# A hybrid decoder step on one core: the first weight group woven into the opening, 16-row products in two row bands, diagonal blocks in the small levels, a factor folded into the first down sum

## What was changed

TensorE multiplies ones while it waits for the first rows. The input rows are normalised in halves; the first 6 tiles of 128 features are transposed, and from then on each unit of group 0 is followed by two transposes and by some of the gate's products. ScalarE and VectorE split one weight unit for every two feature tiles, VectorE makes all of `x_lo`, and the load of the gate's weights moves behind the second weight unit. GpSimd builds the masks ahead of its work on the row statistics. The two halves of `z` and of `s2` have their operands on partitions 0 to 15 and 64 to 79. The small levels of the two 128-row chunks are computed as four 32x32 diagonal blocks, and VectorE works on these alone. The factor ALPHA moves from a GpSimd pass into VectorE's first sum of the MLP.

```diff
+X_LEAD = 6
+GATE_AFTER = {1: range(0, 4), 2: range(4, 6), 3: range(6, 8), 4: range(8, 10), 5: range(10, 12), 6: range(12, KT)}
+        a1T = sb("a1T", [BAND + RANK, T])
+        wa2h = sb("wa2h", [BAND + RANK, P])
...
                 for i in range(UNITS):
+                    if i == 2 and before_third is not None:
+                        before_third()
                     load_unit(UNITS * g + i, i % SLOTS, w[bass.ds(row0 + i * UK * P, UK * P), bass.ds(col, GW)])
...
+            def keep_clock(count):
+                for _ in range(count):
+                    nc.tensor.matmul(gbank[2][:, 0:P], ones[:, :], ones[:, :], start=True, stop=True)
+
+            pe.wait_ge(ones_ready, 1)
+            keep_clock(WARM_FIRST)
             pe.wait_ge(ident_ready, 1)
             pe.wait_ge(prow_landed, 16 * 7)
             transpose(gbank[0][:, 0:P_ALL], prow[0:P_ALL, :], P_ALL).then_inc(g_full[0], 1)
-
-
-            for k in range(KT + HF_SLOTS):
-                if k < KT:
-                    n = k % X_BANKS
-                    if X_FIRST[n] + k // X_BANKS > 0:
-                        pe.wait_ge(g_free[n], X_FIRST[n] + k // X_BANKS)
-                    for i, rows in enumerate([P, P, T - 2 * P]):
-                        if k == 0:
...
+            keep_clock(WARM_NEXT)
+            def start_step(unit):
+
+                for k in (UK * unit + X_LEAD, UK * unit + X_LEAD + 1):
+                    if k < KT:
+                        x_transposed(k)
+                for k in GATE_AFTER.get(unit, ()):
+                    gate_rank(k)
+
+            for k in range(X_LEAD):
+                x_transposed(k)
...
+            def block_levels(h, c, entries, use, out):
+
+                pe.wait_ge(g_free[c], g_available(h, c, use))
+                for m, buf in enumerate(entries):
+                    for d in range(DT):
+                        for r in range(0, CHUNK, BLOCK):
+                            cols = slice(c * CHUNK + r, c * CHUNK + r + BLOCK)
+                            ks = QK[:, DT + d, cols] if buf is None else lev[:, buf, d, cols]
+                            qs = QK[:, d, cols] if buf is None else ks
+                            last = nc.tensor.matmul(out(m, r), ks, qs, start=(d == 0), stop=(d == DT - 1))
                 return last
...
-                            state_update(h, "s2", kt2, vtok[0:16, 2, :])
+                            for d in range(DT):
+                                band = slice(BAND * d, BAND * d + META)
+                                pe.wait_ge(g_free[1 + d], g_available(h, 1 + d, "s2"))
+                                nc.tensor.matmul(gbank[1 + d][:, :], kt2[band, :], vtok[band, 2, :],
+                                                 start=True, stop=True).then_inc(g_full[1 + d], 1)
...
-                    dense_group(pe, HG * h + j, x_hi, x_lo, GROUP_COLS[j], after=sequences(h, j))
+                    if h == 0 and j == 0:
+                        dense_group(pe, 0, x_hi, x_lo, GROUP_COLS[0], after=start_step,
+                                    operand=lambda i: (x_lo_ready, UK * (i + 1)))
+                    else:
+                        dense_group(pe, HG * h + j, x_hi, x_lo, GROUP_COLS[j], after=sequences(h, j))
                     if j == 0:
-                        pe.wait_ge(wa2h_landed, 16 * (h + 1))
+                        pe.wait_ge(wa2h_landed, 16 * DT * (h + 1))
+                        pe.wait_ge(g_free[3], 1)
                         for d in range(DT):
                             pe.wait_ge(g_free[d], g_available(h, d, f"z{d}"))
-                            nc.tensor.matmul(gbank[d][:, 0:T], wa2h[:, d * P:(d + 1) * P], a1T[:, :],
+                            band = slice(BAND * d, BAND * d + RANK)
+                            nc.tensor.matmul(gbank[d][:, 0:T], wa2h[band, :], a1T[band, :],
                                              start=True, stop=True).then_inc(g_full[d], 1)
...
-                            level(h, c, c, c * CHUNK, CHUNK, [None, 0, 1, 2], f"lev_a{c}").then_inc(g_full[c], 1)
+                            block_levels(h, c, [None, 0, 1, 2], f"lev_a{c}",
+                                         lambda m, r: gbank[c][r:r + BLOCK, m * BLOCK:(m + 1) * BLOCK])\
+                                .then_inc(g_full[c], 1)
...
                         for c in range(2):
-                            level(h, c, c, c * CHUNK, CHUNK, [3], f"lev_b{c}")
+                            block_levels(h, c, [3], f"lev_b{c}", lambda m, r: gbank[c][r:r + BLOCK, r:r + BLOCK])
                             large_levels(c).then_inc(g_full[c], 1)
...
-            normalise_rows(0, P, 1)
+            def normalise_half(i, q):
+
+                c = slice(q * (D // 2), (q + 1) * (D // 2))
+                nc.scalar.activation(xrow[:, i, c], xrow[:, i, c], ACT.Identity, bias=nbias[:, i:i + 1],
+                                     scale=rstd[:, i:i + 1]).then_inc(rows_ready[i], 1)
+
+            act.wait_ge(row_scale, 1)
             nc.scalar.activation(params[:, :], gbank[0][:, 0:P_ALL], ACT.Copy).then_inc(g_free[0], 1)
-            normalise_rows(2, T - 2 * P, 2)
+            split_hi(act, 0, 0)
...
-            for k in range(KT):
-                n = k % X_BANKS
+            for i in range(UNITS):
+                for k in (UK * i, UK * i + 1):
+                    n = k % X_BANKS
+                    act.wait_ge(g_full[n], X_FIRST[n] + k // X_BANKS + 1)
+                    if k >= HF_SLOTS:
+                        act.wait_ge(x_lo_ready, k - HF_SLOTS + 1)
+                    nc.scalar.activation(hf[:, k % HF_SLOTS, :], gbank[n][:, 0:T], ACT.Identity,
+                                         bias=params[:, P_INB + k:P_INB + k + 1],
+                                         scale=params[:, P_INW + k:P_INW + k + 1]).then_inc(g_free[n], 1)
+                if i == 0:
+                    act.wait_ge(row_scale, 2)
+                    act.wait_ge(rows_ready[1], 1)
+                    normalise_half(1, 1)
+                else:
+                    split_hi(act, 0, i)
+                if i == 2:
+                    act.wait_ge(wa1_landed, 16)
+                    act.wait_ge(const_ready, 1)
+                    nc.scalar.activation(wa1_parts[:, :, 0:RANK], wa1[:, :, 0:RANK], ACT.Copy).then_inc(wa1_split, 1)
...
+            dve.wait_ge(row_pow, 2)
+            normalise_half(2, T - 2 * P, 0)
             dve.wait_ge(row_pow, 3)
-            nc.vector.tensor_scalar(xrow[:, 1, :], xrow[:, 1, :], mv[:, 1, 0:1], rstd[:, 1:2], ALU.subtract, ALU.mult)\
-                .then_inc(middle_rows_done, 1)
-            for k in range(KT):
...
+            normalise_half(1, P, 0)
+            normalise_half(2, T - 2 * P, 1)
+            for i in range(UNITS):
+                split_lo(dve, 0, i)
-            for i in range(SLOTS):
-                split_lo(dve, 0, i)
             dve.wait_ge(a1_low_ready, 1)
-            nc.vector.tensor_tensor(a1T[:, :], gbank[3][0:RANK, 0:T], a1_low[:, :], ALU.add).then_inc(g_free[3], 1)
+            nc.vector.tensor_tensor(a1T[BAND:BAND + RANK, :], gbank[3][0:RANK, 0:T], a1_low[:, :], ALU.add)
+            nc.vector.tensor_tensor(a1T[0:RANK, :], gbank[3][0:RANK, 0:T], a1_low[:, :], ALU.add).then_inc(g_free[3], 1)
...
-                nc.vector.tensor_reduce(out=att[0:w, k, 0:w], in_=pr.rearrange("p a b -> p b a"), axis=AX_X, op=ALU.add)\
+                nc.vector.tensor_reduce(out=sums, in_=pr.rearrange("p a b -> p b a"), axis=AX_X, op=ALU.add)\
...
-                nc.vector.tensor_tensor(att[:, c, :], att[:, c, :], tmpA[:, :], ALU.add).then_inc(att_ready, 1)
+                for r in range(0, CHUNK, BLOCK):
+                    a = att[r:r + BLOCK, c, r:r + BLOCK]
+                    last = nc.vector.tensor_tensor(a, a, block_sums(c)[r:r + BLOCK, :], ALU.add)
+                last.then_inc(att_ready, 1)
...
-                dve.wait_ge(acc_ready, NB)
-                        nc.vector.tensor_tensor(acc, acc, bank[n][:, 0:N], ALU.add).then_inc(bank_free[n], 1)
+                        if b == 0:
+                            add = nc.vector.scalar_tensor_tensor(out=acc, in0=acc, scalar=ALPHA, in1=bank[n][:, 0:N],
+                                                                 op0=ALU.mult, op1=ALU.add)
+                        else:
+                            add = nc.vector.tensor_tensor(acc, acc, bank[n][:, 0:N], ALU.add)
+                        add.then_inc(bank_free[n], 1)
...
-            for k in range(1, KT, 2):
-                pool.wait_ge(x_hi_ready, k + 1)
-                nc.gpsimd.tensor_tensor(x_lo[:, k, :], hf[:, k % HF_SLOTS, :], x_hi[:, k, :].bitcast(F32), ALU.subtract)\
-                    .then_inc(x_lo_ready[1], 1)
+            for d in range(DT):
+                pool.dma_start(wa2h[BAND * d:BAND * d + RANK, :], w_a2[0, :, d * P:(d + 1) * P]).then_inc(wa2h_landed, 16)
             seq(nc.gpsimd.memset(mask[:, :, :], 0.0))
+            seq(nc.gpsimd.memset(mask2[0:48, 3:5, META:48], 0.0))
```

(137 more changed lines are left out.)

70 lines of the change are left out of this document (11 added, 59 removed).

## The program it belongs to

```python
# rows: 16 meta tokens + 256 prompt tokens, and 8 running sequences x 4 tokens; D_MODEL 2048, 4 heads
def token_mixer(u, conv_state, gla_state, n_lead, w_in, conv_w, w_a2, b_a2, gn_w, w_o):
    proj = u @ w_in
    cb, cc, cx, q, k, v, g, a1, ga, gb = jnp.split(proj, idx, axis=-1)     # a1 has 16 columns
    conv_out, conv_new = short_conv(cc * cx, conv_state, conv_w)
    gk = jax.nn.log_sigmoid((a1 @ w_a2 + b_a2).astype(jnp.float32)) / GATE_NORM
    o, gla_new = gla_sequence(q * DK ** -0.5, k, v, gk, gla_state, n_lead)  # decaying linear attention, by chunks
    o = o * lax.rsqrt(jnp.mean(jnp.square(o), axis=-1, keepdims=True) + EPS) * gn_w
    m = jax.nn.sigmoid(ga) * cb * conv_out + jax.nn.sigmoid(gb) * o * jax.nn.silu(g)
    return m @ w_o, conv_new, gla_new

h = layer_norm(h, ln_in_w, ln_in_b)
mix, cs, gs = token_mixer(h, ...)
h = layer_norm(ALPHA * h + mix, ln1_w, ln1_b)
f = jnp.square(jax.nn.relu(h @ w1)) @ w2                                   # d_ff 8192
h = layer_norm(ALPHA * h + f, ln2_w, ln2_b)
```

## Where the time went without the edit

| what | value |
|---|---|
| the profiled execution | 1964.6 us, span 1962.8 us |
| TensorE (PE) busy | 1929.1 us, 98% of the span |
| VectorE, ScalarE, GpSimd busy | 1089.5, 821.5 and 364.3 us |
| chain that ended last | PE 92%, of it lines 377 to 379 (the weight products) 84%; DVE 3%, DMA 2% |
| DMA | mean 168 GB/s |
| first slice of 40 (49 us) | PE busy 6 tenths; in all others 9, the last 7 |

### Profiler output for the unedited kernel

The page is one execution under the profiler, slowest core; times in us unless marked ns, Lnnn a source line. Parts: engine busy times, 40 slices in busy tenths (PEclk is TensorE's granted clock), DMA queues, the critical chain, the costliest instruction groups (busy, mean ns, idle before and its releaser), DMA issues.

```text
span 1962.8 us, 33540 instructions
## 1 busy us (share of the span) xinstructions
PE 1929.1 (98%) x14212; PEld 1863.3 (95%) x14212; DVE 1089.5 (56%) x1198; ACT 821.5 (42%) x1049; POOL 364.3 (19%) x423
## 2 busy tenths in 40 slices
PE   6999999999999999999999999999999999999997
PEld 4999889998899988999889999999999999999996
DVE  5556555565555655556565795444544454445555
ACT  5534445344453444534453363333433333333331
POOL 4250211402114121141200042000100010001400
PEclk9999999999999999999999999999999999999998
DMA  5645675456654566544655446555555555555552
GB/s 173 186 133 165 194 226 160 132 160 210 220 154 142 156 208 214 161 143 148 221 165 173 149 148 187 168 165 169 164 170 163 162 170 171 163 167 166 169 155 80
DMA packets 176204, 330.19 MB, mean 168 GB/s; under 512 B 11060, under 2 KB 29792, under 8 KB 175880
## 3 DMA queue, kind: packets, MB, share of 16 engines
q1 hardware_dynamic: 161016, 291.21, 49.0%
q10 hardware_dynamic: 9968, 19.16, 2.8%
q0 software_dynamic: 5072, 17.69, 2.8%
HBM read 306.59 MB, written 21.38 MB: 167 GB/s over the span
## 4 chain that ended last, share of the span: by engine, by line
PE 92%; DVE 3%; DMA 2%; ACT 1%; issue 1%; POOL 0%; ACTq 0%; SPq 0%; DVEq 0%; POOLq 0%
PE bank L379 28%; PE bank L377 28%; PE bank L378 28%; PE gbank L409 2%; DMA S<-in_state_gla 2%; DVE w_lo L357 1%; PE gbank L550 1%; PE gbank L534 1%; PE gbank L561 1%; PE gbank L564 1%; PE gbank L585 0%; DVE s_lo L1158 0%; DVE yrow L1569 0%; PE gbank L683 0%; DMA xrow<-in_x_prompt 0%
## 5 line engine op out<-in xcount | busy, mean ns | idle before, releaser
L357 DVE TENSOR_TENSOR w_lo<-raw,w_hi 128x1024 fp32r<-128x1024 f32 x544 | 717.6, 1323 | 788.2 <-ACT w_hi L352 788.1
L352 ACT ACTIVATE w_hi<-raw 128x1024 fp32r<-128x1024 f32 x544 | 574.5, 1058 | 907.3 <-PE bank L379 896.1
L377 PE MATMUL bank<-x_hi,w_hi 128*128 128x288 f32 (+2 forms) x3072 | 916.3, 298 | 2.2 <-DVE w_lo L357 2.2
L378 PE MATMUL bank<-x_lo,w_hi 128*128 128x288 f32 (+2 forms) x3072 | 910.7, 296 | 0.0
L379 PE MATMUL bank<-x_hi,w_lo 128*128 128x288 f32 (+2 forms) x3072 | 908.0, 296 | 0.0
L377 PEld LDWEIGHTS bank<-x_hi,w_hi 128*128 128x128 f32 x3072 | 578.0, 188 | 12.6 <-issue 6.6
L378 PEld LDWEIGHTS bank<-x_lo,w_hi 128*128 128x128 f32 x3072 | 578.1, 188 | 4.1 <-issue 2.9
L379 PEld LDWEIGHTS bank<-x_hi,w_lo 128*128 128x128 f32 x3072 | 577.2, 188 | 0.0
L379 PE MATMUL bank<-f_hi,w_lo 128*128 128x288 f32 x1280 | 379.4, 296 | 0.0
L377 PE MATMUL bank<-f_hi,w_hi 128*128 128x288 f32 x1280 | 378.9, 296 | 0.0
L378 PE MATMUL bank<-f_lo,w_hi 128*128 128x288 f32 x1280 | 373.3, 292 | 0.0
(11 more groups left out here) (248 smaller groups left out, 1064.7 us busy)
## 6 DMA issues: line engine op xcount, KB each, us to landing
raw<-in_w SPq DMA_DIRECT2D x256, 512.0 KB, 3.8
raw<-in_w_in SPq DMA_DIRECT2D x224, 512.0 KB, 3.7
out<-S ACTq DMA_DIRECT2D x36, 512.0 KB, 5.0
raw<-in_w_in SPq DMA_DIRECT2D x64, 256.0 KB, 3.0
S<-in_state_gla POOLq DMA_DIRECT2D x32, 512.0 KB, 6.7
raw<-in_w_o SPq DMA_DIRECT2D x32, 512.0 KB, 3.8
out<-yrow SPq DMA_DIRECT2D x8, 192.0 KB, 2.4
xrow<-in_x_prompt SPq DMA_DIRECT2D x2, 512.0 KB, 7.6
```

The costliest lines, as they stand in the source:

```text
L352: nc.scalar.activation(w_hi[:, s, :, :], raw[:, s, :, :], ACT.Copy).then_inc(hi_ready, 1)
L357: nc.vector.tensor_tensor(w_lo[:, s, :, :], raw[:, s, :, :], w_hi[:, s, :, :].bitcast(F32), ALU.subtract).then_inc(lo_ready, 1)
L377: nc.tensor.matmul(out, wh, a_hi[:, kt, c0:c1], start=(kt == 0), stop=False)
L378: nc.tensor.matmul(out, wh, a_lo[:, kt, c0:c1], start=False, stop=False)
```

## Expected

The prediction took TensorE to bound the kernel and summed 1961.9 - 12 (opening) - 3 (bands) = 1947 us, with blocks, shorter VectorE passes and ALPHA pass at zero. Its range was 1941 to 1955 us for 8 in 10.

## Measured

Run time went down by 1.1%.

The changed kernel takes 1939.01 us, the median of 4 runs (1937.72 to 1940.12). The kernel before took 1960.88 us over the runs beside it (4 runs, 1959.26 to 1962.19). The ratio is 0.9889, with a 95% interval of 0.9871 to 0.9906: 21.9 us less, outside the predicted range by 2 us on the fast side. The profiled execution's span is 1938.2 us; that of before was 1962.8 us, in an execution of 1964.6 us, slower than those four.

The account below looks back on a forecast made before the run.

Parts of the forecast that it names:

- Step 1: Whole kernel: TensorE, busy 98% of the span, sets the time, so only work or idle time taken off it counts.
- Step 2: Start of the kernel: weaving group 0 with transposes and gate products brings the product behind it 12 us earlier.
- the slow first products: Group 0 at the start: their cost was taken off its 27.1 us, leaving 25.5 us for the woven opening.
- Step 3: The two-pass products z and s2, 7.9 and 5.1 us in all: a quarter overlaps, 3 us; full overlap 6.5.
- Step 4: Small levels as diagonal blocks, 17.3 us before: same streamed columns, more weight loads, so zero gain, within 1 us.
- Step 5: MLP's first sum: the ALPHA pass taken from GpSimd lies off TensorE's path and was given nothing.
- The rival: Opening: masks delay statistics to 18 us, units wait 6 us, group 0 ends near 70; 1966 us; slower 0.03.
- The sum: Whole kernel: 1961.9 us before, less 12 for the opening and 3 for the bands, gives 1947 us.

## Afterwards

### Why the kernel became faster, and where the prediction went wrong

**Outcome and main cause.** The kernel went from 1960.9 to 1939.0 us, ratio 0.9889 (0.9871 to 0.9906). The main cause is the diagonal blocks of the small attention levels: with them alone taken back the kernel took 1950.7 us, 11.7 us more. They gain because narrow products whose results lie in different bands of 32 PSUM partitions run on the array at the same time. With the same 32-column passes all sent to one band, 128 of them took 4.17 us in place of 1.25 us, and the kernel 1952.7 us; VectorE had its shorter passes there as well, so these are worth nothing that shows.

**The parts, each by taking it back alone:** blocks 11.7 us, bands (the two halves of each 16-row product on partitions 0 to 15 and 64 to 79) 4.5 us, opening 1.7 us, folded factor 1.5 us (2.9 us in its own stretch of the trace). They add up to 19.4 of the 21.9 us; the remainder is within what the interval on the ratio allows, 3.4 us to either side. Taken as ratios to the kernel before, which was timed beside each, they are 12.7, 4.5, 3.3 and 1.4 us. The last two parts are by themselves no larger than the spread of the times. The trace carries the factor; the opening is worth between 1 and 5 us from one trace to another.

**Step 1, "TensorE bounds the kernel": held.** Its busy share went from 98% to 99%, and the parts are all work or idle time taken off it.

**Step 2, the opening, 12 us: wrong in size.** The prediction had group 0 and the rest of the opening run nearly back to back from 17 to 54 us. The product behind group 0 started at 61.3 us in the trace, and with the old opening alone put back at 63.1 us; that kernel took 1940.7 us. Four terms of the sum were off. The 18 transposes of the first six feature tiles stood ahead of group 0 and took 5.05 us, 18.58 to 23.63 us, where 18 at the later pace would have taken 3.2. TensorE's pace does not decide this: with the full-width levels put back TensorE ran most of these transposes quickly, waited 0.65 us for ScalarE's copy of an earlier tile, and group 0 began at the same 23.63 us. The work woven into the group was under-counted: six transposes take 1.06 us (28.78 to 29.84), and with 32 gate products at 0.14 us the extra work inside the group is 9.8 us, as much as the prediction had given to all transposes and gate products together. The row statistics came at 15.11 in place of 12.11 us, because GpSimd now builds the masks first. And the slow first products were subtracted, though they came back, as the busy time by stretches of the changed kernel shows:

```profile
20.00:24.00 4.00, 4.00 (x16) 2.23 (x15) 3.62 (x8) 3.77 (x6) 0.00 (x0) 0.61 0.31 119
24.00:28.00 4.00, 4.00 (x19) 4.00 (x19) 3.90 (x8) 2.38 (x5) 0.00 (x0) 0.54 0.70 199
28.00:32.00 4.00, 4.00 (x29) 3.56 (x29) 2.52 (x7) 2.12 (x3) 0.00 (x0) 1.00 0.62 197
20.90:27.70 6.80, 6.80 (x27) 5.46 (x27) 6.62 (x14) 5.48 (x9) 0.00 (x0) 0.50 0.43 123
```

Here the columns are length, busy time of PE, PEld, DVE, ACT and POOL, granted clock, DMA share and GB/s. Between 20 and 28 us the clock was granted at 0.61 and 0.54; from 20.9 to 27.7 us it was 0.50, the lower level of 1.2 GHz, and 16 products of group 0 started 0.24 us apart in place of 0.135: 1.7 us. The engine had been kept busy with products of ones until 18.05 us, then waited 1.1 us for its operands and ran the first nine transposes. The clock fell in all six traces with the new opening, between 20.9 and 23.8 us. Put together: 18.58 us, 5.05 us of transposes, 25.5 us for group 0 without its slow start, 9.8 us woven in and 1.7 us of slow products make 60.6 us, and 0.7 us is left over. The base was soft too: the old opening ended at 66.03 us in one execution and, with the other parts of the change beside it, at 63.06 us in another, in which TensorE had its quick pace 9 us earlier.

**Step 3, the bands, 3 us: right in direction, too small.** The rule that "in issue order only the second pass of one half and the first of the other can overlap" failed. A `z` of four passes went from 1.22 to 0.76 us and an `s2` from 1.91 to 1.06 us. Taking 0.2 us for the hand-over from and to the neighbouring products, an estimate from these two rows, a pass took 0.255 us in `z` and 0.43 us in `s2` before; now each set of four takes two such slots and the hand-over, where three slots would be 0.97 and 1.48 us. With the bands alone taken back the kernel took 1943.5 us, 4.5 us more.

**Step 4, the diagonal blocks, zero within 1 us: wrong, and the largest error.** The prediction counted streamed columns ("the columns are the same") and took the array as one pipe. (Its 17.3 us also left out the level computed from `QK` itself, 4.9 us.) That count is right only within one band: there a 32-column pass costs 32.6 ns and four of them more than a full one (114 ns before). Across four bands it costs 9.8 ns. The order of issue matters little: with both halves of a block next to each other the passes took 11.0 ns and the kernel 1940.4 us. In that trace passes started in fours 32 ns apart, some ahead of passes issued before them, so each band works through passes of its own, whatever stands between them. The 16-row products fit the same reading; for them the order was not tested. A sign of it stood in the trace before, in the larger levels, whose products of 16 and 32 columns already lie in four and in two bands. The timeline of a quarter of a microsecond of them, 16 passes of 16 columns and 8 of 32 in one row:

```profile
178.50 0.43 PE L543 MATMUL gbank<-lev 128*16 128x16 f32 x24
```

The 24 passes start within that quarter, some 10 ns apart. One after the other at the pace of full passes (111 ns for 128 columns) their 512 columns would take 0.44 us, an estimate.

The Trainium skill, "TensorE: Matmul & The Clock Gate", Part 3: Packing small matmuls, states that matmuls at different tile positions run concurrently, and gives 2.38x for three column tiles with 512 moving columns. The traces agree that they do: with 32 moving columns four bands gave 4.17 / 1.25 = 3.3x.

**Step 5, the ALPHA pass off the path and worth nothing: wrong.** GpSimd's pass was off the path, but VectorE slowed beside it, and VectorE's weight splits were on it: seven of them took 19.2 us beside the pass, 2.75 us each in place of 1.22, and TensorE sat idle for 2.2 us there. With the pass put back into the changed kernel they took 19.2 us again, and TensorE got through 200 passes in 30 us in place of 220. The Trainium skill, "GPSIMD Engine Reference", 1. Specifications, says that GpSimd's SBUF interfaces are shared with VectorE and contend with its instructions that have two SBUF inputs; the split is such an instruction, and these times agree.

**The rival** (GpSimd's masks ahead of the row statistics hold these up until 18 us, and each weight unit of group 0 then waits 6 us) did not come about. The mask build ran at the start in 11.9 us (3.17 to 15.02) against 14.4 us before, statistics came at 15.11 us, and TensorE waited for no unit of group 0.

**The sum.** The forecast of 1947 us was 8 us too high, and that it came so near is luck. The opening was taken 10.3 us too large and the blocks 11.7 us too small, which nearly cancels; the bands and the factor were each 1.5 us too small; about 1 us is the base, 1960.9 us in place of 1961.9; the rest, some 2.5 us, no single part accounts for.

### What to carry to other kernels

A product with few output columns or few operand rows should be priced by what its band of the array has to do, and only then by the total: four products of 32 columns cost less than a third of their sum if their results lie in four bands, and more than one wide product if they lie in one. When idle time ahead of a stage is to be filled by weaving, subtract first the work that merely moves into the stage. A pass on an engine that is off the path is still not free where the engine that is on the path runs slower beside it.

### What the runs showed of the hardware

- Narrow fp32 passes in four output bands start 9.8 ns apart on average over 128 passes, against 32.6 ns in one band. Swapping the order so that four in a row share a band changes it only to 11.0 ns, and passes then start ahead of others that were issued before them.
- Two 16-row products of two passes each, on operand partitions 0 to 15 and 64 to 79 with results in two PSUM banks, take about the time of one: 1.06 us for four passes of 512 columns, of which one takes 0.43 us, against 1.91 us with the operands of both on partitions 0 to 15.
- VectorE's subtraction of two 128x1024 SBUF tensors takes 1.22 us alone and 2.75 us while GpSimd multiplies a 128x1152 tensor, which itself takes 3.87 us.
- 54 products of ones, 15.2 us of TensorE's time, did not keep the clock: 1.1 us of waits and nine transposes later it was granted at 0.50, from 20.9 to 27.7 us. The time at which TensorE reaches its quick pace moved the end of the old opening by 3 us between two traces.
